# First projection unit computed slice by slice, and the cached sequences compressed two units later

**Trace summary.** The page is one execution under the profiler, slowest core; times in us unless marked ns, Lnnn a source line. Parts: engine busy times, 40 slices in busy tenths (PEclk is TensorE's granted clock), DMA queues, the critical chain, the costliest instruction groups (busy, mean ns, idle before and its releaser), DMA issues.

```text
span 1693.9 us, 34629 instructions
## 1 busy us (share of the span) xinstructions
PE 1637.3 (97%) x13283; PEld 1593.1 (94%) x13283; DVE 749.5 (44%) x1363; ACT 508.5 (30%) x766; POOL 166.0 (10%) x320
## 2 busy tenths in 40 slices
PE   4999999999999999999999999999999999999995
PEld 4999999999999989899989999899999999999995
DVE  4434444311112134444453556655443444455685
ACT  3111121122122233333332333543232333333331
POOL 0000000000000000000000074065000100000000
PEclk8999999999999999999999999999999999999998
DMA  9766766464543423223223566566243444577773
GB/s 259 213 192 198 184 191 184 126 179 143 176 150 119 112 63 88 69 62 87 70 62 126 161 161 160 156 158 177 80 125 116 134 140 139 155 213 212 210 237 99
DMA packets 361092, 249.18 MB, mean 147 GB/s; under 512 B 17373, under 2 KB 345699, under 8 KB 360194
## 3 DMA queue, kind: packets, MB, share of 16 engines
q1 hardware_dynamic: 332578, 203.28, 42.8%
q0 software_dynamic: 15104, 38.81, 7.2%
q10 hardware_dynamic: 13312, 5.78, 1.5%
HBM read 229.60 MB, written 27.03 MB: 152 GB/s over the span
## 4 chain that ended last, share of the span: by engine, by line
PE 90%; DMA 3%; DVE 3%; SPq 2%; ACT 1%; issue 1%; DVEq 1%; ACTq 0%
PE bank L692 16%; PE bank L693 16%; PE bank L694 16%; PE bank L757 7%; PE bank L1098 4%; PE bank L1099 4%; PE bank L1100 4%; PE bank L708 3%; PE bank L709 3%; PE bank L710 3%; PE bank L886 2%; PE bank L957 1%; PE bank L974 1%; SPq L385 1%; PE bank L867 1%; DMA w1p<-in_cmp_w_v 1%
## 5 line engine op out<-in xcount | busy, mean ns | idle before, releaser
L692 PE MATMUL bank<-xh,wh 128*128 128x260 f32 x1952 | 562.4, 288 | 5.4 <-DVE wl L680 5.0
L693 PE MATMUL bank<-xl,wh 128*128 128x260 f32 x1952 | 552.7, 283 | 0.0
L694 PE MATMUL bank<-xh,wl 128*128 128x260 f32 x1952 | 552.5, 283 | 0.0
L680 DVE TENSOR_TENSOR wl<-wst,wh 128x2048 fp32r<-128x2048 f32 (+1 forms) x141 | 288.8, 2048 | 360.0 <-ACT wh L675 359.7
L692 PEld LDWEIGHTS bank<-xh,wh 128*128 128x128 f32 x1952 | 369.4, 189 | 8.0 <-issue 7.3
L693 PEld LDWEIGHTS bank<-xl,wh 128*128 128x128 f32 x1952 | 369.4, 189 | 0.0
L694 PEld LDWEIGHTS bank<-xh,wl 128*128 128x128 f32 x1952 | 369.2, 189 | 0.0
L675 ACT ACTIVATE wh<-wst 128x2048 fp32r<-128x2048 f32 (+1 forms) x141 | 242.6, 1720 | 134.0 <-PE bank L694 109.1
L708 PE MATMUL bank<-xh,wh 128*128 128x260 f32 x512 | 155.2, 303 | 1.2 <-DVE wl L680 1.2
L1098 PE MATMUL bank<-xh,wh 128*128 128x264 f32 (+1 forms) x512 | 147.3, 288 | 0.0
L709 PE MATMUL bank<-xl,wh 128*128 128x260 f32 x512 | 145.1, 283 | 0.0
(11 more groups left out here) (314 smaller groups left out, 2106.0 us busy)
## 6 DMA issues: line engine op xcount, KB each, us to landing
wst<-in_w_in SPq DMA_DIRECT2D x77, 1024.0 KB, 5.8
wst<-in_w_out SPq DMA_DIRECT2D x32, 1024.0 KB, 5.9
stage<-in_cache_cmp_k SPq DMA_DIRECT2D x128, 128.0 KB, 2.8
stage<-in_cache_cmp_v SPq DMA_DIRECT2D x128, 128.0 KB, 2.8
merge_gates<-sig POOLq DMA_DIRECT2D x32, 260.0 KB, 2.5
sig<-merge_gates POOLq DMA_DIRECT2D x32, 260.0 KB, 2.9
wst<-in_w_up_pool SPq DMA_DIRECT2D x16, 512.0 KB, 4.4
wst<-in_w_up_nsa SPq DMA_DIRECT2D x16, 512.0 KB, 4.2
```

Of the source, the lines that this page charges most:

```text
L680: dve.tensor_tensor(wl[:, b, 0:k], wst[:, b, 0:k], wh[:, b, 0:k].bitcast(F32), ALU.subtract).then_inc(w_lo[b], 1)
L692: pe.matmul(bank[:, 0:HALF], wh[:, b, k, :], hi[:, rows], start=(at == 0), stop=False)
L693: pe.matmul(bank[:, 0:HALF], wh[:, b, k, :], lo[:, rows], start=False, stop=False)
L694: last = pe.matmul(bank[:, 0:HALF], wl[:, b, k, :], hi[:, rows], start=False, stop=end)
```

**Old kernel.**

| what | value |
| --- | --- |
| time, median of 3 runs | 1695.01 us (1694.34 to 1699.32) |
| the profiled execution, its own time | 1695.66 us |
| its span | 1693.9 us |
| mean granted TensorE clock | 0.988 |
| TensorE busy | 1637.3 us, 97% |
| VectorE busy | 749.5 us, 44% |
| ScalarE busy | 508.5 us, 30% |
| mean DMA rate | 147 GB/s |

**Computes.**

```
h = x @ w_in + b_in          # x: 520 x 2048
u, z_pool, q, kv, g_nsa, z_nsa, g_mrg = split(h)
def compress(k, pe, w1, w2): # k: the cached rows, gathered by page
    blk = k.reshape(B, n, 32, N_KV_HEADS, 128) + pe[:, None, :]
    h = silu(einsum('bnjhd,jde->bnhe', blk, w1))
    return h @ w2
# ... attention over compressed, selected and windowed rows, pooling,
# two up-projections, gates, output projection, layer norm
```

**Change tried.** The prompt rows are loaded in eight pieces of 256 columns instead of four of 512, with a quarter of the first unit's weights ahead of every second piece; the small tables come after them. TensorE turns a slice and, two slices behind, multiplies the first unit's slice. Then the second unit runs, then the third in full, and then the first compression; the second compression takes the first one's second layer with it. All units in the compressions are numbered two later, so that the last pair of them is the first two plain units, and the plain loop runs from 2 to 20. The compression weights are issued ahead of the first pages.

```diff
@@ SyncE
-                cols = slice(c * 512, (c + 1) * 512)
+                cols = slice(c * 256, (c + 1) * 256)
                 sp.dma_start(xn1[:, :, cols], x_prompt[0, :, cols].rearrange("(r p) c -> p r c", p=P)).then_inc(x_in[c], 16)
-            load_x(0)
+            gate_unit = w_in_unit(C_GA)
+            for c in range(4):
+                sp.dma_start(wst[:, 0, 4 * c:4 * c + 4, :], gate_unit(0)[:, 4 * c:4 * c + 4, :]
+                             ).then_inc(x_in[2 * c] if c < 3 else w_in_s[0], 16)
+                load_x(2 * c)
+                if c == 0:
+                    sp.dma_start(xs1, x_sample.rearrange("b s c -> (b s) c")).then_inc(xs_in, 16)
+                load_x(2 * c + 1)
...
-            for c in range(1, 4):
-                load_x(c)
-            sp.dma_start(xs1, x_sample.rearrange("b s c -> (b s) c")).then_inc(xs_in, 16)
...
-            load_unit(0, 0, gate_unit(0), first=True)
+            load_unit(1, 0, gate_unit(1), first=True)
+            load_unit(0, 1, gate_unit(2))
+            load_w1_parts(sp, cmp_w1_k, (0, 1))
             sp.wait_ge(small_in, 128)
             for slot in range(4):
                 load_pages(cache_cmp_k, slot * 4, slot, stage, page_in)
-                if slot == 1:
-                    load_unit(1, 0, gate_unit(1), first=True)
-            load_w1_parts(sp, cmp_w1_k, (0, 1))
...
@@ TensorE
+            def turn_x(k):
+                if k % 2 == 0:
+                    pe.wait_ge(x_in[k // 2], 32 if k in (0, 4, 8) else 16)
+                if k >= 4:
+                    pe.wait_ge(x_lo, k - 2)
+                for r in range(RT):
+                    last = pe.transpose(pb[4 + k % 4][:, r * P:(r + 1) * P], xn1[:, r, k * P:(k + 1) * P], ident[:, :])
+                last.then_inc(x_tr, 1)
+            def first_unit(k):
+                pe.wait_ge(x_lo, k + 2)
+                if k % 4 == 0:
+                    pe.wait_ge(*((w0_lo, k // 4 + 1) if k < 12 else (w_lo[0], 1)))
+                start, stop = k == 0, k == KD - 1
+                for bank, rows in zip(banks_of[0], halves):
+                    pe.matmul(bank[:, 0:HALF], wh[:, 0, k, :], xh[:, k, rows], start=start, stop=False)
+                    pe.matmul(bank[:, 0:HALF], wh[:, 0, k, :], xl[:, k, rows], start=False, stop=False)
+                    last = pe.matmul(bank[:, 0:HALF], wl[:, 0, k, :], xh[:, k, rows], start=False, stop=stop)
+                if stop:
+                    last.then_inc(w_used[0], 1)
+            for k in range(KD + 2):
+                if k < KD:
+                    turn_x(k)
+                if k >= 2:
+                    first_unit(k - 2)
...
+            unit(pe, 1, 0, x_passes, banks_of[1])
...
-            def compress_sequence(kv, r, par, new_w1=False):
+            def compress_sequence(kv, r, par, new_w1=False, ahead=4, behind=None):
                 n = r * 2 + (kv * NB + par)
-                fill = r + kv * 4
-                for part in range(4):
+                fill = r + (kv * 4 + 1)
+                for part in range(ahead):
                     unit(pe, par, fill, x_passes, banks_of[par], part, 8)
+                if behind is not None:
+                    second_layer(0, behind)
...
-                for part in range(4, 8):
+                for part in range(ahead, 8):
                     unit(pe, par, fill, x_passes, banks_of[par], part, 8)
...
+                if ahead < 8:
+                    second_layer(kv, n)
+            for kv in range(2):
+                if kv == 0:
+                    compress_sequence(0, 0, 0, new_w1=True, ahead=8)
+                    compress_sequence(0, 0, 1, behind=0)
...
-            for j in range(21):
+            for j in range(2, 21):
@@ ScalarE
+            def first_hi(c):
+                act.wait_ge(*((x_in[2 * c], 32) if c < 3 else (w_in_s[0], 16)))
+                act.activation(wh[:, 0, 4 * c:4 * c + 4], wst[:, 0, 4 * c:4 * c + 4], copy).then_inc(w0_hi if c < 3 else w_hi[0], 1)
...
+            out_tile(sig[:, 0, :], 0, 0, T_GA)
+            split_hi(act, 0, 1)
+            load_w1_parts(act, cmp_w1_k, (2, 3))
...
+            act.wait_ge(spilled[1], 1)
+            out_tile(sig[:, 1, :], 1, 0, T_GA + 1)
...
@@ VectorE
+            def first_lo(c):
+                dve.wait_ge(*((w0_hi, c + 1) if c < 3 else (w_hi[0], 1)))
+                dve.tensor_tensor(wl[:, 0, 4 * c:4 * c + 4], wst[:, 0, 4 * c:4 * c + 4],
+                                  wh[:, 0, 4 * c:4 * c + 4].bitcast(F32), ALU.subtract).then_inc(w0_lo if c < 3 else w_lo[0], 1)
...
+                if not started:
+                    split_lo(dve, 1, 1)
                 if ahead:
                     if started:
                         dve.wait_ge(acc_ready, n)
                     turn_slots(n + 1, 1 - par, (0, 1))
-                split_lo(dve, 1 - par, r + par)
+                if started:
+                    split_lo(dve, 1 - par, r + (par + 1))
...
+            split_lo(dve, 0, 1)
             turn_slots(0, 0, range(4))
```

More of the change, by code:

```diff
@@ L189, in build @@
             sem, ("acc_ready", "z_ready", "s1_ready", "c2_ready", "c2_evac"))
-        x_in = [sem(f"x_in{c}") for c in range(4)]
+        x_in = [sem(f"x_in{c}") for c in range(8)]
+        w0_hi, w0_lo = sem("w0_hi"), sem("w0_lo")
         xs_in, x_tr, x_hi, x_lo = map(sem, ("xs_in", "x_tr", "x_hi", "x_lo"))
@@ L387, in load_pages @@
                                  ).then_inc(landed[slot], 16)
-            gate_unit = w_in_unit(C_GA)
-            load_unit(0, 0, gate_unit(0), first=True)
+            load_unit(1, 0, gate_unit(1), first=True)
+            load_unit(0, 1, gate_unit(2))
+            load_w1_parts(sp, cmp_w1_k, (0, 1))
             sp.wait_ge(small_in, 128)
@@ L407, in load_sequence, with load_plain @@
                     load_pages(cache, b * NPG + slot * 4, slot, stage, page_in)
+            def load_plain(j):
+                b, n = plain(j)
+                load_unit(b, n, w_in_unit(plain_col(j))(0))
             for kv, cache in enumerate((cache_cmp_k, cache_cmp_v)):
                 if kv == 1:
-                    load_unit(0, 4, gate_unit(8))
-                    load_unit(1, 4, gate_unit(9))
+                    load_unit(0, 5, gate_unit(10))
                     load_sequence(cache, 0, 29)
+                load_unit(1, 4 * kv + 1, gate_unit(8 * kv + 3))
+                if kv == 1:
                     sp.wait_ge(acc_ready, NB)
@@ L417, in _ @@
                 load_sequence(cache, 1, kv * 32 + 1)
-                with sp.Fori(1, NB // 2) as r:
+                with sp.Fori(1, NB // 2 - kv) as r:
                     for par in range(2):
-                        load_unit(par, r + kv * 4, gate_unit(r * 2 + (kv * 8 + par)))
+                        load_unit(par, r + (kv * 4 + 1), gate_unit(r * 2 + (kv * 8 + par + 2)))
                         load_sequence(cache, r * 2 + par, r * 8 + (kv * 32 + par * 4 - 3))
-            def load_plain(j):
-                b, n = plain(j)
-                load_unit(b, n, w_in_unit(plain_col(j))(0))
+            for par in range(2):
+                load_plain(par)
+                load_sequence(cache_cmp_v, NB - 2 + par, 53 + par * 4)
             def load_half(kv, h):
@@ L429, in load_half @@
                 sp.dma_start(w1p[:, :, :], w[0, h * KD:(h + 1) * KD].rearrange("j d e -> d j e")).then_inc(w1p_in, 16)
-            load_plain(0)
-            load_plain(1)
+            load_plain(2)
+            load_plain(3)
             sp.wait_ge(acc_ready, 2 * NB)
@@ L435, in _ @@
             for j in range(2, 21):
-                load_plain(j)
+                if j >= 4:
+                    load_plain(j)
                 if j in (8, 10, 12):
@@ L722, in _ @@
             pe.wait_ge(const_ready, 1)
+            pe.wait_ge(xs_in, 16)
+            for k in range(KD):
+                last = pe.transpose(pb[2][:, k * NB:(k + 1) * NB], xs1[:, k * P:(k + 1) * P], ident[0:NB, 0:NB])
+            last.then_inc(x_tr, 1)
[6 more added lines that the diff above has]
+                    last = pe.transpose(pb[4 + k % 4][:, r * P:(r + 1) * P], xn1[:, r, k * P:(k + 1) * P], ident[:, :])
+                last.then_inc(x_tr, 1)
+            def first_unit(k):
[14 more added lines that the diff above has]
+                    first_unit(k - 2)
+            pe.sem_inc(phase, 1)
             pe.wait_ge(small_in, 128)
@@ L727, in _, with second_layer @@
             pe.transpose(pb[4][:, 128:136], psnat, ident[0:8, 0:8]).then_inc(x_tr, 1)
[L728 to L743, removed]
-            def compress_sequence(kv, r, par, new_w1=False):
+            unit(pe, 1, 0, x_passes, banks_of[1])
+            def second_layer(kv, n):
+                pe.wait_ge(s1_ready, n + 1)
+                pe.wait_ge(c2_evac, n + 1)
+                if kv == 0:
+                    last = pe.matmul(pb[7][:, 0:P], w2[:, 0, :], s1, start=True, stop=True)
+                else:
+                    for h in range(NKV):
```

(88 more changed lines are left out.)

**Forecast.** TensorE, busy 97% of the span, was taken to bound the kernel, its work unchanged. The first compression's end at 63.5 us answers to 34.2 against 54.1: 19.9 us gained, less a microsecond given back: 1676 us, range 1668 to 1685.

**After the run.** Run time went down by 1.1%.

The changed kernel took 1677.17 us in the median (1675.55 to 1680.44), against 1695.79 us (1694.34 to 1699.32) before: a ratio of 0.989 with a 95% interval of 0.9868 to 0.9911, 18.6 us less. On the chip of a later experiment it took 1678.96 us against 1697.39 us, a ratio of 0.9891 (0.9875 to 0.9908).

What follows compares the result with a forecast made beforehand.

Steps and rivals of the forecast that it cites:

- The wait for the compression weights (9.1 us) and the low clock behind it (2.9 us) vanish: Ahead of and in the first compression: TensorE's 9.1 us wait is covered; its first 64 matmuls, 10.04 us, take about 7.2.
- this deadline at about 56 us: Before the first compression: its weights have until about 56 us to arrive, so the 9.1 us wait is covered.
- The slices take 1.15 us each, so the first unit ends at 23.5 us: At the start: four transposes and six matmuls a slice, 18.4 us for 16; rows and one unit landed by about 21.9.
- The second unit's weights land at 26 us and it starts at 30: After the first unit: weights land near 26 us and a 4.3 us split lets the second unit start near 30 us.
- 2.9 us of low clock there: At the second unit's start: 2.9 us left for the low clock after a gap of some 6 us.
- 63.5 us forecast: End of the first compression, after two units (23.4 us) and its 7.2 us; answers to 34.2 us against 54.1 before.
- A microsecond given back between the first and the second compression: Short way between these compressions: VectorE turns half of the pages only after the first result, costing a microsecond.
- No new waits later: Later in the compressions: TensorE hardly waits today and is expected to stay so; no size given.
- The way to the other side: Start at the low clock (about 2.3 us a slice), over a microsecond's page wait per compression: about 1702 us; slower 0.03.
- That the slices matter at all: At the start: the first unit, multiplied slice by slice while rows arrive, should end near 23.5 us.

**Why the prediction held in its time, and which of its steps did not.**

The forecast was 1676 us; the kernel took 1677.17 us, from 1695.79 us. The main cause of the gain: TensorE, which does the same work in both kernels and is busy 97 to 98% of the span, has two and a half more units to run while the first compression's weights and pages arrive. With that compression moved back to stand right behind the first unit, and all else kept, TensorE waited 18.9 us and the kernel took 1696.42 us, no faster than before; with one unit between, it waited 4.2 us and took 1684.69 us. The smaller part of the gain is an earlier first unit, whose weights come in quarters among the rows. With those weights loaded whole behind the rows and the two units kept ahead of the compression, the kernel took 1684.04 us, against 1697.39 us for the kernel before on the same chip: 13.4 of the 18.4 us are there without the quarters. These 13.4 us also hold what the other changes to the order of the loads are worth, which was not measured by itself.

The time came out within about a microsecond, but not by a sum that was right in each term. A late start was made up by a low clock that did not come, and a microsecond given back at one place by 1.7 us lost at another. That part is luck.

- **The wait for the compression weights (9.1 us) and the low clock behind it (2.9 us) vanish.** Right. In the changed kernel the pages are the last to be ready, at 49.85 us, and the first compression starts at 55.58 us and takes 7.16 us instead of 10.04. The prediction had this deadline at about 56 us.
- **The slices take 1.15 us each, so the first unit ends at 23.5 us.** The pace was right (1.16 us) and the end wrong: 29.9 us. This is the step that failed. The prediction took the end from the loads (rows and one unit landed by 21.9 us), and with 18.4 us of slices that leaves a start at about 5 us. But the loads did not set the end: TensorE worked without a wait from the first slice to the last. It waited 6.7 us for the sample rows, which it turns first, took 1.8 us for them and came to the first slice at 8.48 us; and the first matmuls ran 0.21 us apart, the pace of the lower level, until about 13.5 us, where they later ran 0.12 us apart. 8.48 + 18.4 = 26.9 us; the 3.0 us to 29.9 are about what that pace costs, by subtraction.
- **The second unit's weights land at 26 us and it starts at 30.** It started at 32.37 us. Their split waited for ScalarE, not for the load: ScalarE was held to TensorE's pace by the slices and came to them at 28.09 us. With all slices turned first it was ready before they landed and split them at 25.19 us, so the forecast of the landing was good to a microsecond.
- **2.9 us of low clock there.** Absent from the profiled execution, where the gap was 2.0 us instead of some 6 and the granted clock stayed at 1.00. This missing term made up for the late start: 30 + 2.9 = 32.9 forecast, 32.37 measured. So the end of the first compression, 63.5 us forecast and 62.74 measured, came out by two errors of opposite sign. In a second profiled execution of the same kernel part of it was there: the two units ahead of the first compression took 24.8 us instead of 23.2.
- **A microsecond given back between the first and the second compression.** Absent: from 62.74 to 68.73 us are half a unit (5.8 us) and a second layer (0.22 us), with no wait.
- **No new waits later.** Right: TensorE waited for no pages in the compressions. But 1.7 us were lost at about 400 us, where a wait for the prompt's compression weights grew from 1.5 to 1.7 us and the granted clock of its stretch was 0.90 instead of 1.00. The third compression began at 84.69 us before and at 87.58 us after, with two more units (23.0 us) done by then: 84.69 + 23.0 - 87.58 = 20.1 us gained. Less 1.7 that is the 18.4 us between the spans. The clock fell there as well in the kernel before with only its loads reordered (0.79 over 8 us), so this is no price of the change alone.
- **The way to the other side: the whole start at the lower level, and a wait for pages in every compression, 1702 us.** Neither came. The slower pace held until about 13.5 us, five of the 21 us of slices.
- **That the slices matter at all.** The sum credited the early end of the first unit to them. With the slices turned first and the unit behind them the kernel took 1677.7 us, the same within the interval, and its first compression started 0.26 us later. What matters of that part of the change is that the first unit's weights come in quarters among the rows: with them loaded whole behind the rows, the kernel took 1684.04 us against 1678.96 us on the same chip, and the unit started at 25.55 us instead of 20.58, at the lower clock.

The sum of the parts, measured with the slices turned first: 9.1 us of wait and 2.9 us of low clock behind it; 26.28 - 20.58 = 5.7 us of earlier start of the first unit; and 3.0 us of low clock at its start, since in the kernel before its first half took from 26.28 to 35.0 us, 8.75 us instead of 5.75. Off that go 0.8 us that the three units ahead of the compression took beyond 34.5 us, 0.4 of it for turning the small tables. That makes 19.9 us, and that kernel's third compression, at 87.84 us, says the same: 84.69 + 23.0 - 87.84 = 19.85. The changed kernel is 0.26 us better, which gives the 20.1 us.

**What to carry to other kernels.**

When the first use of a large load stalls the engine that sets the time, look for whole pieces of its own work that need only what is there already, and count how many of them reach from its start to the last arrival: here three units of 11.5 us, where half a unit had stood, covered it with 5.7 us to spare, and one fewer left a wait of 4.2 us. A finer overlap of one such piece brought the first compression forward by 0.26 us and showed in no time, because the next piece was ready only later; see when the second piece can start before you slice the first. Splitting a load in quarters so that its preparation ends with the other operand's can be had without interleaving the matmuls: here that was worth 5.1 us.

**What the runs showed of the hardware.**

The lower clock came after far shorter gaps than the 5 and 9 us of the kernel before, and not each time. Ahead of the second unit a gap of 2.02 us stood in three profiled executions. In the first one of the changed kernel the granted clock of 32 to 36 us was 1.00; in a second one of the same kernel it was 0.65, which cost 1.6 us; with the first compression moved between the second and the third unit it was 0.77. The first wait for the weights of the prompt's compression, near 400 us, came in all eight profiled executions of this study. After 1.51 and 1.53 us of it the granted clock stayed at 1.00. After 1.59 to 1.76 us (six times) it fell five times, each time to 0.79 over the 8 us behind the wait, and stayed at 1.00 once (after 1.64 us).

At the very start the matmuls stood 0.21 us apart although the column of the granted clock (the third number from the end) read 1.00:

```profile
9.00:14.00 5.00, 5.00 (x26) 4.89 (x25) 2.26 (x4) 2.23 (x4) 0.00 (x0) 1.00 1.12 337
```

The Trainium skill's page "TensorE: Matmul & The Clock Gate", section "What's actually happening", gives the lower level, 1.2 GHz, as the default of an idle array; the pace in the trace agrees with that and the column does not show it. So at the start of a kernel the pace of the matmuls is the safer thing to read.

In two executions of the changed kernel the first slice was turned at 8.48 and 8.30 us, and the matmuls came to 0.12 us apart at about 13.5 and 12.9 us. The same section of the Trainium skill says of a kernel's start that the number of matmuls at the lower level differs from run to run; these traces agree.
